# A rope table fetched earlier, and four x fetches in four places, in a decoder layer on eight cores

**Profiler page.** One profiled execution on the slowest core, in us unless ns is written; L12 is line 12 of the kernel. 1 busy time (PEld: TensorE's weight loads), 2 busy tenths in 40 slices (PEclk: granted clock), 3 DMA queues, 4 the chain that ended last, 5 costly groups with the idle time before them and its releaser, 6 DMA issues.

```text
span 1718.3 us, 27365 instructions; the slowest of 8 cores (1697.3 to 1718.3 us)
## 1 busy us (share of the span) xinstructions
PE 1513.9 (88%) x8233; PEld 709.2 (41%) x8233; DVE 1178.8 (69%) x2281; ACT 850.7 (50%) x1454; POOL 74.9 (4%) x86
## 2 busy tenths in 40 slices
PE   4655668989999899989998999899998999888996
PEld 1223334434544354434443454345443454334532
DVE  2786746666887588858796688758885879664416
ACT  3943335751695157733775168625773378513200
POOL 4022000000000000000000000010000000000000
PEclk9877788999999999999999999999999999998998
DMA  9999994466165725574256605572356426632556
GB/s 152 193 115 128 137 119 117 154 183 141 38 201 176 169 49 154 182 197 99 80 188 192 148 27 176 167 187 52 129 184 189 106 74 185 194 106 86 169 165 195
DMA packets 99143, 245.04 MB, mean 143 GB/s; under 512 B 16340, under 2 KB 35924, under 8 KB 98264
## 3 DMA queue, kind: packets, MB, share of 16 engines
q1 hardware_dynamic: 65720, 182.22, 33.2%
q0 software_dynamic: 33280, 61.07, 24.8%
HBM read 252.47 MB, written 37.10 MB: 169 GB/s over the span
## 4 chain that ended last, share of the span: by engine, by line
PE 60%; DVE 12%; issue 10%; ACT 8%; DMA 7%; another core or an unknown queue 2%; DVEq 1%; ACTq 0%; POOL 0%; SPq 0%; POOLq 0%
PE ps L726 12%; PE ps L741 11%; PE ps L764 9%; PE ps L433 8%; PE ps L807 6%; DMA wdn<-wdn_b 6%; PE ps L479 3%; PE ps L483 2%; PE ps L789 2%; DVE xh L1258 1%; DMA w_in_sb<-w_in 1%; ACT L961 1%; PE ps L824 1%; ACT pg_sb L1079 1%
## 5 line engine op out<-in xcount | busy, mean ns | idle before, releaser
L741 PE MATMUL ps<-h1T,wgu 128*128 128x512 bf16 x1408 | 337.6, 379 | 10.8 <-DVE hidT L1629 10.8
L726 PE MATMUL ps<-h1T,wgu 128*128 128x512 bf16 x1408 | 338.9, 380 | 2.8 <-ACT h1T L1118 1.5
L764 PE MATMUL ps<-wdn,hidT 128*128 128x512 bf16 x1232 | 289.7, 388 | 34.3 <-DMA wdn<-wdn_b 29.8
L741 PEld LDWEIGHTS ps<-h1T,wgu 128*128 128x128 bf16 x1408 | 136.9, 98 | 177.6 <-issue 17.5
L1629 DVE TENSOR_TENSOR hidT<-hs_sb,ps 128x512 bf16<-128x512 f32 x176 | 120.4, 684 | 125.5 <-PE ps L741 87.0
L726 PEld LDWEIGHTS ps<-h1T,wgu 128*128 128x128 bf16 x1408 | 137.3, 98 | 166.3 <-issue 8.4
L764 PEld LDWEIGHTS ps<-wdn,hidT 128*128 128x128 bf16 x1232 | 117.5, 100 | 172.7 <-issue 52.0
L1258 DVE SCALAR_TENSOR_TENSOR xh<-xh,st,vrow_sb 128x1024 f32<-128x1024 f32 (+1 forms) x132 | 168.1, 1282 | 8.1 <-DVE st L1615 0.9
L433 PE MATMUL ps<-hidT,w_in_sb 128*128 128x512 bf16 x736 | 165.9, 382 | 1.3 <-ACT mix_sb L929 1.1
L1125 ACT ACTIVATE hs_sb<-ps 128x512 f32<-128x512 f32 x176 | 105.0, 596 | 105.7 <-PE ps L728 62.2
L1079 ACT ACTIVATE pg_sb<-ps 128x512 bf16<-128x512 f32 x128 | 69.1, 591 | 117.9 <-PE ps L663 116.6
(11 more groups left out here) (278 smaller groups left out, 2089.8 us busy)
## 6 DMA issues: line engine op xcount, KB each, us to landing
wgu<-wgu_b SPq DMA_DIRECT2D x176, 512.0 KB, 4.2
wdn<-wdn_b SPq DMA_DIRECT2D x198, 256.0 KB, 3.5
xh<-xmain POOLq DMA_DIRECT2D x32, 512.0 KB, 9.1
yp<-xh SPq DMA_DIRECT2D x32, 512.0 KB, 5.5
xh<-vrow_sb SPq DMA_DIRECT2D x28, 512.0 KB, 5.0
wgu_b<-w_gu POOLq DMA_DIRECT2D x6, 1536.0 KB, 100.0
hidT<-xmainT POOLq DMA_DIRECT2D x8, 1024.0 KB, 22.5
hidT<-xpreT POOLq DMA_DIRECT2D x7, 1024.0 KB, 17.8
```

Source lines behind the costliest of these rows:

```text
L726: m = pe.matmul(bG[:, :], wgu[:, sl, 0, k, :], h1T[:, k, :], start=k == 0, stop=k == 7)
L741: m = pe.matmul(bU[:, :], wgu[:, sl, 1, k, :], h1T[:, k, :], start=k == 0, stop=k == 7)
L764: m = pe.matmul(ps[s][:, :], hidT[:, f, s * 128:(s + 1) * 128], wdn[:, i % 4, f2, :], start=f == 0, stop=f == NF - 1)
```

**Starting point.**

| what | value |
|---|---|
| time, median of 3 runs | 1722.57 us (1721.41 to 1749.09) |
| the profiled execution's own time | 1719.87 us |
| its span, slowest core (6) | 1718.3 us |
| spans of cores 0 to 7 | 1711.6, 1711.5, 1716.7, 1697.3, 1703.8, 1705.0, 1718.3, 1708.5 us |
| PE busy | 1513.9 us (88%) |
| DVE, ACT busy | 1178.8 us (69%), 850.7 us (50%) |
| chain that ended last | PE 60%, DVE 12%, issue 10%, ACT 8%, DMA 7% |
| idle before the down matmuls (L764) | 34.3 us, of it 29.8 us for `wdn<-wdn_b` |
| rope table fetches: us to landing, least, median, longest | 3.9, 5.0, 68.1 |
| last rotation of the first tile (DVE L1379) | starts at 152.68 us, lasts 2.79 us |
| VectorE asks for the second tile's table | after 234.0 us, waits 26.8 us |

**Reference program.**

```python
def decoder_layer(x, positions, ...):
    z = x @ w_in + b_in                       # 1024 -> 1792
    xr, gate, q, k, v = split(z)
    xc = causal_conv(xr)                      # width 4
    y_lru = gelu(gate) * rg_lru(xc)           # recurrence over the sequence
    q, k = rope(q, positions), rope(k, positions)
    y_attn = window_attention(q, k, v)        # window 128, sinks
    mixed = concat(rms_norm(y_lru), rms_norm(y_attn))
    h1 = layer_norm(ALPHA * x + mixed @ w_out + b_out)
    hid = silu(h1 @ w_gate) * (h1 @ w_up)     # 1024 -> 2816
    return layer_norm(ALPHA * h1 + hid @ w_down)
```

**Change tried.** The second tile's rope table is issued directly behind the store of the sample's recurrent state, ahead of the stores of the sample's h. The four `x_load` of the next tile, issued before behind the down blocks 7, 8, 9 and 10, are issued behind gate/up blocks 18 and 20 and behind down blocks 4 and 7. The waits that were asked for by row block 0 alone in the second tile are now asked for by all four.

```diff
-X_LOAD = (7, 8, 9, 10)
+X_GU, X_DN = (18, 20, None, None), (None, None, 4, 7)
...
         def x_load(n, s):
             if n > M0 + 1:
                 sp.wait_ge(*d_y[s][n - 2])
-            elif s == 0:
+            else:
                 sp.wait_ge(*d_hs.all())
                 sp.wait_ge(*d_sto.all())
                 sp.wait_ge(*s_p[NB // 2, "PV"])
...
         sp.dma_start(out=lrus, in_=st_out[0:16, 512:1024]).then_inc(*d_sto.tick("lrus"))
+        rope_load(M0 + 1)
         sp.wait_ge(*o_v[SMP, 0, 1, "ADD"])
         sp.dma_start(out=hs_d, in_=xh[0:NS, 1, 0, :]).then_inc(*d_hs.tick("h"))
         sp.wait_ge(*o_a[SMP, 0, "HTC"])
         sp.dma_start(out=hsT_d, in_=h1T[:, 7, :]).then_inc(*d_hs.tick("T"))
-        rope_load(M0 + 1)
...
                 for s in range(4):
                     if T > M0 and f == Y_STORE[s]:
                         y_store(T - 1, s)
+                    if n < TEND and f == X_GU[s]:
+                        x_load(n, s)
...
                 dn_load(T, i)
                 for s in range(4):
-                    if n < TEND and i == X_LOAD[s]:
+                    if n < TEND and i == X_DN[s]:
                         x_load(n, s)
```

**Outcome.** Faster: a run takes 1.4% less time than it did.

The changed kernel takes 1700.14 us (median of 4 runs, lowest 1695.05) against 1722.56 us; the ratio is 0.986, with an interval of 0.982 to 0.990. That is a gain of 1.0 to 1.8%, within 2%. The ratio leaves out one slow execution of each kernel, 1749.09 us before and 1720.30 us after; in the second, the cores of one die show a lower granted clock (0.93) than the others (0.96).

What follows compares the result with a forecast made beforehand. TensorE stalls behind transfers: the rope table in front, down weights in down stages. Core 6 was to fall to about 1689 us, core 0 to about 1702 us, setting the end; 1722.6 less a rounded 18 gives 1704 us, range 1689 to 1716.

Steps and rivals of the forecast that it cites:

- Three quarters of the waits for down weights: Down stages: spacing the x fetches removes three quarters of TensorE's waits, 22 us on core 6 and 10 us on core 0.
- the strongest way to a loss: End of gate/up: y stores, first four down blocks and moved fetches crowd, weights 5 us late in 7 tiles, giving 1735 us.
- The early rope table: Front part, second tile: issued when its buffer frees, table lands at about 224 us; gain about 7 us on core 6, none on core 0.
- Core 0 or its like: End of kernel: core 0, from 1711.6 to about 1702 us, sets the end, about 17 us under the profiled run.

**Why the prediction was right in its time, and which of its steps were off.**

The forecast was 1704 us, in a range of 1689 to 1716 us; measured were 1700.14 us, from 1722.56 us. The direction and the size held. The steps:

**The main cause is the distance between the x fetches.** Before, the four fetches of the next tile's x went out behind four neighbouring down blocks, each 512 KB and followed by an accumulating fetch of 512 KB. For some 12 us the DMA engines were full (share 1.00, 266 GB/s), and the down weights, 256 KB a block, came late. Core 6, tile 11, the down loads issued as the stage begins, then those issued behind the fetches:

```profile
L1923 SPq DMA_DIRECT2D wdn<-wdn_b x3: 320/320/320, 917.7 to 921.9; - x3
DMA to landing us min/median/max: 2.5/2.6/2.8
...
L1923 SPq DMA_DIRECT2D wdn<-wdn_b x4: 319/320/694, 932.1 to 938.2; - x4
DMA to landing us min/median/max: 8.5/9.3/11.6
```

After the change no down load of that stage on core 6 takes over 5.8 us from block 4 on. TensorE waited for down weights 21.3 us in the mean of the cores, 29.8 us on core 6. With the change it waits 0.0 us, and the stretch from the first to the last down matmul fell from 1158.3 to 1139.7 us. With the x fetches alone, and the rope table where it was, the stretch was 1136.4 us and the ratio 0.989 (0.983 to 0.996). With the early table and all four fetches in the down stage, but three blocks apart, the stretch was 1140.0 us and the ratio 0.983 (0.980 to 0.986): same stage, same bytes, and the waits for down weights fell to 4.7 us. That is what shows distance to be the cause. With all four behind neighbouring gate/up blocks the stretch was 1160.7 us and the ratio 1.0026 (1.0008 to 1.0045), with 24.2 us of waits for gate/up weights after the front. So leaving the down stage does not help by itself; how much of these 24.2 us comes from the nearness of the fetches and how much from the y stores and the first four down blocks, which go out at the same place, was not separated. The trace also shows that the fetches of both issuing queues take part: the x copies are issued by SyncE, the accumulating ones by GpSimd, and the share stood at full while both were out. The Trainium skill, DMA: Bandwidth & Descriptors, section "Issuing engines are not separate DMA queues", says that DMAs started by the scalar, sync or gpsimd engine run on the same 16 DMA engines and interleave; this case's trace agrees, with SyncE's down loads at 8.5 to 11.6 us while GpSimd's fetches were out. Which of the two kinds of fetch costs more was not tried.

**Three quarters of the waits for down weights were to vanish.** All of them did, 21.3 us in the mean. This term was too small.

**A term was missing: the clock after a wait.** In the kernel before, core 6, a wait of 4.96 us in tile 9's down stage is followed by eight matmuls that take 3.57 us, where eight after a wait of 0.76 us took 1.89 us:

```profile
563.41 1.89 PE L764 MATMUL ps<-wdn,hidT 128*128 128x512 bf16 x8 [0.76 <-DMA wdn<-wdn_b]
570.25 3.57 PE L764 MATMUL ps<-wdn,hidT 128*128 128x512 bf16 x8 [4.96 <-DMA wdn<-wdn_b]
```

```profile
563.00:580.00 17.00, 11.63 (x57) 4.59 (x58) 6.94 (x18) 2.56 (x5) 0.85 (x1) 0.80 0.70 190
```

The granted clock is 0.80 over that stretch, a mixture of 1.2 and 2.4 GHz, and 1.00 in all of tile 11's down stage after the change. The term is small. Between the first and the last down matmul TensorE was busy 1103.2 us before and 1100.6 us after, in the mean of the cores, so the slower matmuls had cost about 2.6 us beyond the waits. On core 6, where the waits were longest, the busy time of the down matmuls was 289.7 us against 282.9 us on core 3 after the change, 6.8 us. (The mean duration of one, 388 against 379 ns, times 1232 would make it 11 us; durations overlap, so busy time is the measure.) The Trainium skill, TensorE: Matmul & The Clock Gate, section "Part 1: The HAM clock gate", says that the throttled clock is the default and activity releases it; the eight slow matmuls after the long wait agree.

**The moved fetches were named as the strongest way to a loss, 5 us in each of 7 tiles, 1735 us.** (7 times 5 us on top of the forecast 1704 us would be 1739 us.) The mechanism is there and small: waits for gate/up weights after 345 us rose from 0.6 to 6.9 us a core. At the last two of the 22 gate/up blocks, where the moved fetches go out, TensorE waits 6.3 us a core in all seven tiles together, where it waited 0.1 us before; 2.0 us of that is in the first tile. The forecast's sum had left it out. Between the first and the last down matmul, in the mean of the cores, the waits for down weights fell by 21.2 us, the busy time by 2.6 us, and the waits for gate/up weights rose by 4.5 us (0.5 to 5.0). That gives -19.3 us, against 18.6 us measured; the rest is 0.7 us more of waits for VectorE before down matmuls.

**The early rope table was to bring 7 us on the worst core.** This step failed. The forecast let the table take as long as before, 68.1 us, and land at about 224 us; issued 33 us earlier on core 6 it took 28.5 us and landed at 188 us. The waits for the rotated q fall from 11.6 to 0.2 us in the mean, but waits for gate/up weights in the front rise from 2.2 to 11.1 us, and the first down matmul comes at 352.8 us, where it came at 352.6. By itself the early table gave a ratio of 0.9977 (0.9954 to 1.0), about 4 us and perhaps nothing. The reason is a backlog: the weights' casts keep the DMA engines at 0.93 to 1.05 up to 261 us, and table, xT and gate/up weights all stand in it. With three quarters of the down weights' cast left out, the first down matmul came at 333.2 us with the early table and at 333.9 us with the late one: the backlog sets most of this time, not the table. A part is the moved fetches' doing: both kernels that have the early table and no fetch in gate/up reach the first down matmul at 348.8 us in the mean, and 2.0 us of the 4.0 us to the changed kernel's 352.8 us are its waits at the last two gate/up blocks of the first tile. These means come from one execution each, whose cores lie 4 to 15 us apart, so the 4 us are not firm. The forecast had seen that core 0 waited for weights instead of the table, yet took its start of 348.0 us as what every core would reach; it was one draw out of 346 to 362 us.

**Core 0 or its like was to set the end at 1702 us.** It ended at 1687.0 us. Of its 24.6 us, 17.7 lie behind the last down matmul of tile 14 (line L764), where in the profile before cores 0 and 1 took 210.8 and 210.2 us with matmuls of about 437 ns at a granted clock of 0.81, and the six others 194.0 us in the mean. No part of the change acts there, and the mean after is 194.0 us over all cores, none above 196.8 us. A single profile's core spans hold such draws, and the forecast built its sum on two of them. That its total came within 4 us of the measured time is in part luck: the table brought less than it said, the down stages brought more, and the loss in gate/up was left out.

**What to carry to other kernels.**

Where a steady stream of weights feeds TensorE, space large side transfers by several weight blocks (three were enough here) before looking for a stage with spare room: the gate/up stage, with a DMA share of 0.56 before its end, had no room for four fetches behind neighbouring blocks. Before crediting an earlier small fetch with the wait that it ends, ask what else stands in the same backlog; if the start of the next stage is the same on cores with and without the wait, the fetch is not what sets it. A wait can cost TensorE more than its length where the clock falls with it, as after the 4.96 us above; judge by busy time, since durations of overlapping matmuls add up to more than the time lost.

**What was not expected of the hardware.**

The same four fetches, moved from down to gate/up but kept behind neighbouring blocks, cost as much as before: 24.2 us of waits after the front against 21.9 us (21.3 + 0.6). The table of 240 KB took 68.1 us to land on core 6 while casts were under way, 28.5 us when issued 33 us earlier, and 3.9 us at the least later in the kernel. And with the four fetches three blocks apart the four executions lay within 2.1 us (1689.52 to 1691.61), where three of the four of the full change lay 7.9 us apart (1695.05 to 1702.95); the runs don't tell why.
